# A hybrid decoder layer on one core: the exponential of the next head issued inside this one, with index products and search bits moved

## The diff under test

ScalarE's exponential becomes a function, `weigh`. That of head 0 is issued ahead of the heads; that of head h + 1 stands behind the copy of the second group of head h (the only group, where there is one). The index pairs of a head go to its last groups instead of its first ones, on TensorE and on ScalarE. VectorE does 10 search bits instead of 8 among the heads of a block; the other 5, which were two ahead of the attention's normalisation, one behind it, and the rest behind the memory's maximum, all stand between the normalisation and the gates.

```diff
-HIGH_TAIL = 7
+HIGH_TAIL = 5
...
+def late(pairs, groups_of, n):
+
+    first = max(0, len(groups_of) - len(pairs))
+    if n == len(groups_of) - 1:
+        return pairs[max(0, n - first):]
+    return pairs[n - first:n - first + 1] if n >= first else []
...
+    def weigh(j, h):
+
+        w = width(j)
+        act.wait_ge(s.nb, NH * j + h + 1)
+        act.activation(m.p[:, h % 2, 0:w], m.p[:, h % 2, 0:w], ACT.Exp, bias=m.nmax[:, h:h + 1], scale=SCALE,
+                       accum_out=m.l[:, h:h + 1]).then_inc(s.exp, 1)
...
             w = width(j)
+            weigh(j, 0)
             for h in range(NH):
                 pairs = pairs_at(i, h)
-                act.wait_ge(s.nb, NH * j + h + 1)
-                act.activation(m.p[:, h % 2, 0:w], m.p[:, h % 2, 0:w], ACT.Exp, bias=m.nmax[:, h:h + 1], scale=SCALE,
-                               accum_out=m.l[:, h:h + 1]).then_inc(s.exp, 1)
                 end = share(LOW_OPS - LOW_TAIL, NH, h)
-                for n, c in enumerate(chunks(w, 512)):
+                groups_of = chunks(w, 512)
+                for n, c in enumerate(groups_of):
                     take_group(("t", j, h, c))
-                    if n < len(pairs):
-                        rectify(i, *pairs[n])
+                    if n == min(1, len(groups_of) - 1) and h + 1 < NH:
+                        weigh(j, h + 1)
+                    for pair in late(pairs, groups_of, n):
+                        rectify(i, *pair)
                     refine(u, q, min(2, end))
                     q, end = q + min(2, end), end - min(2, end)
-                for pair in pairs[len(chunks(w, 512)):]:
-                    rectify(i, *pair)
...
-            if indexed(i):
-                for _ in range(2):
-                    search(i, done)
-                    done += 1
             dve.wait_ge(s.exp, NH * (j + 1))
...
-            if indexed(i):
-                search(i, done)
-                done += 1
+        if indexed(i):
+            for it in range(done, HIGH):
+                search(i, it)
         if attended(j + 1):
             gate(j + 1)
...
-        if indexed(i):
-            for it in range(done, HIGH):
-                search(i, it)
         if i - 1 < NT:
             select(i - 1)
...
-                for n, c in enumerate(chunks(width(j), 512)):
+                groups_of = chunks(width(j), 512)
+                for n, c in enumerate(groups_of):
                     turn_group(("t", j, h, c), m.p[:, h % 2, :], c[0], c[1] // P)
                     next_values()
                     waiting.append((h, c))
-                    if n < len(pairs):
-                        index_pair(i + 1, *pairs[n])
-                for pair in pairs[len(chunks(width(j), 512)):]:
-                    index_pair(i + 1, *pair)
+                    for pair in late(pairs, groups_of, n):
+                        index_pair(i + 1, *pair)
```

## The program it belongs to

```python
def indexer_scores(q_idx, w_idx, k_idx, valid):       # 8 index heads of 64
    dots = jnp.einsum("bqhd,bld->bqhl", q_idx, k_idx) * (IDX_DIM ** -0.5)
    s = jnp.einsum("bqh,bqhl->bql", w_idx * (N_IDX_HEADS ** -0.5), jax.nn.relu(dots))
    return jnp.where(valid, s, -jnp.inf)
...
def one_block(args):                                   # 128 queries; 16 blocks
    scores = indexer_scores(qib, wb, k_idx, valid)
    _, sel = lax.top_k(scores, n_sel)                  # n_sel = 256
    ...
    return attend_selected(qb, k_sel, v_sel, sel <= tb[None, :, None])   # softmax over 8 heads
```

## The kernel as it stood

| | |
|---|---|
| time, median of 3 | 2949.89 us |
| the profiled execution's time, its span | 2945.82 us, 2943.7 us |
| mean granted TensorE clock | 0.819 of full speed |
| TensorE matmul busy | 2294.8 us (78%) |
| VectorE busy | 1490.5 us (51%) |
| ScalarE busy | 1107.0 us (38%) |
| chain that ended last | PE 55%, ACT 22%, DVE 15%, issue 5% |

### Profiler output for the unedited kernel

One profiled execution on the slowest core, in us unless ns is written; L12 is line 12 of the kernel. 1 busy time (PEld: TensorE's weight loads), 2 busy tenths in 40 slices (PEclk: granted clock), 3 DMA queues, 4 the chain that ended last, 5 costly groups with the idle time before them and its releaser, 6 DMA issues.

```text
span 2943.7 us, 34364 instructions
## 1 busy us (share of the span) xinstructions
PE 2294.8 (78%) x12592; PEld 1850.0 (63%) x12592; DVE 1490.5 (51%) x3413; ACT 1107.0 (38%) x2233; POOL 115.4 (4%) x174
## 2 busy tenths in 40 slices
PE   7999999996567776777867767676777677888865
PEld 5777777765445565665655656565666575876853
DVE  2333333333565546556576666666667624233580
ACT  1111111101354445455554637364656474341100
POOL 0000000000000000000000000000000000000004
PEclk9999999996667768778887778777888778997656
DMA  6111111116010100100101010101000000013001
GB/s 234 66 65 65 65 65 65 59 36 195 28 46 31 52 22 31 49 25 31 36 16 38 16 52 15 38 1 38 15 24 22 17 22 31 22 68 127 8 1 29
DMA packets 58411, 137.57 MB, mean 47 GB/s; under 512 B 13904, under 2 KB 26872, under 8 KB 57248
## 3 DMA queue, kind: packets, MB, share of 16 engines
q1 hardware_dynamic: 56096, 125.26, 12.9%
q0 software_dynamic: 2176, 10.49, 1.1%
HBM read 96.83 MB, written 38.90 MB: 46 GB/s over the span
## 4 chain that ended last, share of the span: by engine, by line
PE 55%; ACT 22%; DVE 15%; issue 5%; DMA 2%; SPq 1%; POOL 1%; PEld 0%; DVEq 0%; ACTq 0%; PEldq 0%; POOLq 0%
PE psum L563 11%; PE psum L1255 9%; PE psum L1215 9%; PE psum L596 8%; ACT sb_lowj L872 7%; PE psum L1247 5%; PE psum L1201 5%; ACT sb_p L926 5%; ACT sb_r L888 3%; ACT sb_ptb L860 2%; ACT sb_ncand L877 2%; DVE sb_sc L1081 1%; ACT sb_way L875 1%; PE psum L610 1%; PE psum L1697 1%
## 5 line engine op out<-in xcount | busy, mean ns | idle before, releaser
L1247 PE MATMUL psum<-sb_con,sb_p 128*128 128x128 f32 x1280 | 261.3, 334 | 316.4 <-ACT sb_p L926 274.8
L1247 PEld LDWEIGHTS psum<-sb_con,sb_p 128*128 128x128 f32 x1280 | 185.6, 175 | 375.9 <-ACT sb_p L926 312.1
L1255 PE MATMUL psum<-sb_v,sb_ptb 128*128 128x64 f32 x2176 | 366.7, 326 | 0.8 <-ACT sb_ptb L860 0.8
L1255 PEld LDWEIGHTS psum<-sb_v,sb_ptb 128*128 128x128 f32 x2176 | 364.0, 251 | 2.5 <-ACT sb_ptb L860 1.3
L563 PE MATMUL psum<-sb_w,sb_xt 128*128 128x512 f32 (+5 forms) x1088 | 324.8, 459 | 0.5 <-DVE sb_xt L382 0.5
L872 ACT ACTIVATE sb_lowj<-sb_sc,sb_ncand,sb_scl 128x384 bf16<-128x384 f32 (+13 forms) x224 | 313.5, 1399 | 4.6
L860 ACT ACTIVATE sb_ptb<-psum 128x512 f32<-128x512 f32 (+3 forms) x352 | 184.7, 532 | 336.5 <-PE psum L1255 333.9
L1019 DVE TENSOR_SCALAR_CACHE_REDUCE sb_bias<-sb_sc,sb_c 128x384 bf16<-128x384 f32 (+13 forms) x210 | 309.6, 1474 | 2.5
L1237 PE MATMUL psum<-sb_ks,sb_qa 128*128 128x512 f32 (+3 forms) x640 | 195.0, 439 | 131.6 <-DVE sb_mx L1009 112.5
L1201 PE MATMUL psum<-sb_ks,sb_qi 128*128 128x512 f32 (+3 forms) x608 | 231.4, 523 | 82.3 <-DVE sb_mx L1009 65.7
L977 DVE SCALAR_TENSOR_TENSOR sb_sc<-sb_r,sb_widx,sb_sc 128x512 f32<-128x512 f32 (+3 forms) x266 | 182.0, 684 | 201.7 <-ACT sb_r L888 183.2
(11 more groups left out here) (327 smaller groups left out, 2298.2 us busy)
## 6 DMA issues: line engine op xcount, KB each, us to landing
qt_s<-sb_qt SPq DMA_DIRECT2D x32, 512.0 KB, 2.7
sb_x<-in_x_prompt SPq DMA_DIRECT2D x16, 512.0 KB, 4.0
xt_s<-sb_xt SPq DMA_DIRECT2D x16, 512.0 KB, 2.6
sb_qa<-xt_s SPq DMA_DIRECT2D x16, 512.0 KB, 5.5
sb_qa<-qt_s SPq DMA_DIRECT2D x16, 512.0 KB, 3.6
sb_qa<-qt_s SPq DMA_DIRECT2D x32, 256.0 KB, 4.8
sb_xres<-in_x_prompt SPq DMA_DIRECT2D x16, 512.0 KB, 4.2
out_y_prompt<-sb_y SPq DMA_DIRECT2D x16, 512.0 KB, 2.9
```

The costliest lines, as they stand in the source:

```text
L1247: mm = pe.transpose(m.turn[slot][:, x * P:(x + 1) * P], src[:, lo + x * P:lo + (x + 1) * P], ident)
L1255: mm = pe.matmul(o, m.ptb[:, g, x * P:(x + 1) * P], v, start=st, stop=sp)
```

## Expected

No engine is full among the heads; a program-order loop bounds them. Transposes' 274.8 us wait plus about 60 us of slow starts make some 330 us reachable; a third, about 105 us, gained gives 2845 us, range 2765 to 2918.

## Timing with the edit

The edit saved 5.2% of the run time.

The kernel takes 2796.51 us (median of 4 runs, 2793.62 to 2801.13) against 2948.97 us before (4 runs, 2947.52 to 2951.98): a ratio of 0.9483, with a 95% interval of 0.9466 to 0.9501, or 152.5 us less. The profiled execution has a span of 2791.7 us and a mean granted TensorE clock of 0.840 of full speed; before it was 2943.7 us at 0.819.

What follows compares the result with a forecast made beforehand.

Steps and rivals of the forecast that it cites:

- The cause: Among the heads: exponential issued while TensorE still has last groups and index products removes most of its transposes' 274.8 us wait.
- The clock term: First four transposes behind each wait for the exponential: 1.12 us instead of 0.60, some 120 starts, about 60 us more.
- the discount to a third of the reach: Over all heads: of some 330 us of waits and slow transposes, a third gained, about 105 us, given new waits.
- Its own counts per head: Gain per head: about 1.3 us in 12 blocks with index pairs, 2 to 2.5 us in the four without.
- The slower outcome: ScalarE stands at the next head's maximum, holding up copies and rectifications; two searches per block added; near 2985 us, chance 0.08.
- The spread over the blocks: About 1.3 us gained per head in 12 indexing blocks; 2 to 2.5 in the other four, where one wait was 3.05.
- The loop closes at VectorE: Indexing blocks: exponential, rectification, accumulation, search, mask becomes the next limit; two more searches per block, 1.94 us each plus small operations.
- work under the exponential: At each head's end: TensorE still has last groups and index products to do during the exponential; no separate size.
- the place of the other five: Between normalisation and gates: five searches, about 13 us, fit in VectorE's 14.7 us wait for the gates, costing nearly nothing.

## Looking back

### Why the prediction was right, and where it was not

The kernel went from 2949.0 to 2796.5 us; the forecast was 2845 us, 2765 to 2918. Direction, cause and range held; of the forecast's size, 105 us, the measured 152.5 us is half as much again. Several steps behind that size did not hold. In what follows a block's heads are the stretch from its first exponential to its last product with the values.

**The cause is the early exponential, as forecast.** ScalarE now issues the next head's exponential inside the current head, and TensorE no longer stands before a head's transposes. The transposes' wait for the exponential fell from 274.8 to 29.9 us, though every engine does the same work. Issued early with nothing else changed, the kernel took 2754.4 us, 197.8 us less than before; with the rest of the change and the exponential at its old place, 2926.0 us, 26.2 us less.

**The clock term held in kind, not in place or size.** The forecast counted the first four transposes behind each wait as slow, 1.12 instead of 0.60 us at some 120 starts, about 60 us. In the trace before, 92 of the 114 waits for the exponential were followed by four transposes in a row; 41 of these groups ran slow (over 1 us), 43 fast (under 0.7 us), and together they took 25.5 us more than at 0.60. After the change the transposes were busy 15.3 us less, and more fell elsewhere: the products with the values by 25.2 us (before, after)

```profile
L1255 PE MATMUL psum<-sb_v,sb_ptb 128*128 128x64 f32 x2176 | 366.7, 326 | 0.8 <-ACT sb_ptb L860 0.8
```

```profile
L1262 PE MATMUL psum<-sb_v,sb_ptb 128*128 128x64 f32 x2176 | 341.5, 309 | 4.9 <-ACT sb_ptb L868 4.8
```

and the index products by 20.8. All matmuls together were busy 41.4 us less, TensorE was idle 110.6 us less, and in the block of 1408 keys the granted clock rose from 0.74 to 0.81.
**The step that failed in size is the discount to a third of the reach.** The forecast counted the transposes' waits for the exponential and the slow matmuls behind them, some 330 us, as what the change can reach, and took a third of it, for new waits on copies and score tiles that it did not price. Its own counts per head add up to 189 to 205 us, nearly twice the 105. The change took 152.5 of the 330 us, 46%; the early exponential alone took 197.8, 60%.

**What the forecast lacked is a term for the clock in the other two parts.** With the exponential alone moved, TensorE's matmuls were busy 2220.8 us and TensorE idle 530.9; with the late index products and the moved search bits added, 2253.4 and 538.3 us, at a granted clock of 0.840 instead of 0.849. So of the 40.0 us between the two profiled spans 32.6 are slower matmuls. What lowers the clock at nearly the same idle time no run shows.

**The slower outcome did not come.** There ScalarE, in order, would have stood at the next head's maximum and held up the copies. It does stand there longer, 132.6 instead of 99.0 us (before, after):

```profile
L926 ACT ACTIVATE sb_p<-sb_p,sb_nmax 128x128 f32<-128x128 f32 (+15 forms) x128 | 152.5, 1191 | 99.0 <-DVE sb_nmax L1013 99.0
```

```profile
L902 ACT ACTIVATE sb_p<-sb_p,sb_nmax 128x128 f32<-128x128 f32 (+15 forms) x128 | 153.2, 1197 | 132.6 <-DVE sb_nmax L1027 132.4
```

These 33.6 us are small beside the 244.9 us by which the transposes' wait fell.

**The spread over the blocks was half wrong.** 1.3 us per head was forecast in the twelve blocks that index, 2 to 2.5 in the last four. Measured over all heads, the twelve gave (49.7 + 67.1 + 21.3) / 96 = 1.4 us, the four (21.4 - 7.2) / 32 = 0.4. The 2 to 2.5 came from one row, a wait of 3.05 us. It was taken at the last head of a block, the only one ahead of which TensorE has no next scores to compute; of the 32.4 us that the last four blocks waited in 32 heads, 11.8 fell on their four last heads. The waits of the kernel before, for blocks 0 to 11 (745 to 2217 us) and 12 to 15 (2217 to 2650), show the difference:

```profile
PE psum L1247 <- ACT sb_p L926: 242.4, 88, 5.3
```

```profile
PE psum L1247 <- ACT sb_p L926: 32.4, 26, 3.5
```

242.4 us over 96 heads is 2.5 us each; 32.4 over 32 is 1.0. And in blocks 12 and 13, where ScalarE still refines, the early exponential stood between the copies, and the waits changed place: the transposes waited 17.0 us for the exponential and 12.4 for copies before, and 27.5 us for copies after. Nothing was gained there. The heads took 167.5 us instead of 160.3, but not by waiting: TensorE was idle 31.4 us in them, 32.2 before, and its matmuls took 7.9 us longer, at a granted clock of 0.75 and 0.76 instead of 0.80. With the exponential moved alone these heads took 167.6 us, with everything but it 165.4, and with it behind the last copy 159.0; so how much of the loss is the exponential's stays open.

**"The loop closes at VectorE" held, but in the other blocks.** It was forecast for the blocks that index, without saying which. With no search among the heads, blocks 0 to 3 lost another 31.5 us and blocks 4 to 7 another 19.3: there the exponential waits for the maximum, which stands on VectorE behind accumulations and searches. In blocks 8 to 11 the loop is not VectorE's load: dropping all ten bits gave 13.2 us, putting two of them back between the blocks 12.9. Those two cost what they do because one makes a pair in the fourth head: from that head's exponential to the next these blocks take 13.4 us with the pair, 10.2 with one bit there and 10.0 with none. The pair stands ahead of a product that frees one of the two tiles through which the transposed groups go (4.54 us of TensorE's wait in one block).

**The late index products were taken for a help; with the early exponential they cost.** The forecast had them as work under the exponential. With the pairs in the first groups again and all else changed, the kernel took 2777.8 us, 19 us less, 14.6 of it in the heads of blocks 8 to 11. TensorE waited no less there (66.9 us, 64.9 with the pairs late); its matmuls took 16.6 us less.

**The two extra searches had no price of their own in the 105 us; the place of the other five was priced rightly.** With the searches at their old places the change takes 2771.2 us, 25 us less. The five between normalisation and gates fit there, as forecast: between the blocks the time is the same, 740.8 and 743.3 us, and leaving the place behind the memory's maximum gained nothing, since VectorE only waits longer for ScalarE's refinement. The two waits over the whole run, before

```profile
DVE sb_gate L1091 <- ACT sb_gate L903: 235.6, 16, 17.8
...
DVE sb_fix L1068 <- ACT sb_way L875: 44.0, 14, 13.7
```

and after

```profile
DVE sb_fix L1082 <- ACT sb_way L883: 153.2, 14, 13.7
...
DVE sb_gate L1105 <- ACT sb_gate L918: 118.7, 15, 16.2
```

add up to nearly the same, 280 and 272 us: the slack was moved, not used. One gain wasn't foreseen, the first exponential 10.7 us earlier than with the old places.

What stays open is the order that limits blocks 8 to 11 behind all this. With the exponential alone moved their heads still take 312.6 us; that the two-tile rings on ScalarE's and TensorE's side set it fits the waits there, but no run tested it.

### What to carry to other kernels

Where engines run in program order and hand over through two tiles, a long operation belongs where its consumer has other work and no short operation that frees a tile stands behind it; the same work, moved, gave 198 us of 2952. Parts of a change that together help the old order can cost in the new one (26 us gained, then 42 lost), so time them again on top of the main part. Split a difference into TensorE's idle and busy time before you explain it by a wait: of 40 us lost to those parts, 32.6 were the same matmuls at a lower granted clock. Price a wait by its sum over the stretch divided by its heads, not by one row: the row at a loop's last turn is not like the others.

### What the runs showed that was not expected

Ten searches less on VectorE in each of blocks 8 to 11 moved the time no more than two less (327.1 and 327.4 us of heads), though VectorE was busy 91 us less in them, 131.8 instead of 222.8 us. VectorE's busy time there was no limit; what two searches fewer moved is the distance behind the fourth exponential. Two orders with the same idle time on TensorE can differ by 28 us of 2792: with the search bits at their old places it was idle 540.5 us, with the change 538.3, and the same 12,592 matmuls took 2222.8 and 2253.4 us, at a granted clock of 0.847 and 0.840. And in blocks 12 and 13, where the transposes waited only 17.0 us for the exponential in 16 heads, issuing it earlier gained nothing: they then waited 27.5 us for copies instead of 12.4.
